# Hybrid decoder layer on 8 cores: the first two steps' input projections taken together, quarter by quarter of x

## The chip, the cores and the metric

One Trainium2 chip, 8 of its cores, one launch. Every core computes 64 of the 512 tokens; nothing is exchanged. The metric is the device time in microseconds (us) of the slowest core.

A core has TensorE (PE: matrix products, accumulated in PSUM), VectorE (DVE), ScalarE (ACT), GpSimd (POOL) and SyncE (SP, which here only issues transfers). All transfers go from main memory to the on-chip memory (SBUF) or back over 16 DMA engines per core.

## The reference, cut to what matters

A layer of three parts, each with a residual and a norm: a mixer (an RG-LRU branch beside a convolution branch), cross-attention and a PEER expert block. The change lies in the first piece of the mixer:

```
proj = x @ w_in + b_in
xr, gr, ca, cg, g_rnn, g_conf = jnp.split(proj, IN_SPLITS, axis=-1)
xr = _causal_dwconv(xr, rnn_conv_w, rnn_conv_b)
h = _rg_lru(xr, rnn_w_a, rnn_b_a, rnn_w_x, rnn_b_x, rnn_lambda)   # scan over all tokens
c = ca * jax.nn.sigmoid(cg)
```

The scan needs `xr` of all 512 tokens, so each core computes the `xr` column of the projection for a window of 512 tokens that ends with its own 64. The other five projections are computed for its own tokens (and a halo of 32).

## The kernel before

**Tiling.** x of the window comes transposed as four quarters `xw` 0 to 3 (each 128 x 2048, 1 MB: 4 blocks of 128 features by 512 tokens). Weights come in tiles of the same size, 1 MB. All tiles pass through a ring of 7 buffers in SBUF, in one order, `load_order()` (L131): SP issues tile after tile and, before each, waits until the buffer's last tile has been used (L324 to L338).

**Exact products.** The `xr` products are done in a fast mode on split numbers. ACT rounds a quarter of x to `x_hi` (L846), DVE makes the rest, `x_lo` (L1116); the same for the weights, `w_hi` in two halves by `w_his` (ACT, L780) and `w_lo` by `w_los` (DVE, L1008). For each of 16 blocks of features PE then does three products, `w_hi*x_hi`, `w_hi*x_lo`, `w_lo*x_hi` (L460 to L462), 48 in all, into one PSUM bank (`xr_bank`, bank 0).

**Steps.** A loop over c = 0 to 15 (L499) takes one block of 128 `xr` features each. In step c, PE does `xr(c, 0)` and `xr(c, 1)` (48 products), then the tiles of `SLOTS[c]`, products with the other weights ("window tiles" `cg0`, `ca0`, ... at L430 and L434 are 24 small products each; others are L417). In the middle of the tiles stands `lru_gates(c)`, six products of the gates (L472 to L474). Step 0 has 3 window tiles (gates after the second), step 1 has 7 (gates after the fourth), step 2 has 8 tiles.

**The chain of the LRU in a step.** The last `xr` product counts `xr_half`; DVE adds bias and mask (`lru_padded`, L1036, mark `xp`), ACT does the first tap of the convolution (L815), DVE the other three (L1046), ACT and DVE split the result (L819, L1053, mark `xc_lo`), PE does `lru_gates(c)`, ACT and DVE do the gates, the root (L837) and the scan, and DVE stores the own tokens (L1098, mark `own`). `xr(c)` may begin only when `xp` of c-1 is read out of the bank and `w_lo` of c is made. `w_his(c+1)` and `w_los(c+1)` stand in step c on ACT and DVE, behind the convolution.

**Rows of biases.** `load_row` (L304) on ACT loads the biases of the window tiles in 6 small transfers each; ACT issues 12 of them, `b_cg0` into `residual` and `b_ca0` into `work` (`gfm`), at the head of its step 0 (L857 to L859). They are first needed in step 3.

## Time and profile before

| what | us |
|---|---|
| three timed runs | 1167.9, 1188.69, 1166.56; median 1167.9 |
| the profiled execution | 1165.44 |
| its span on the slowest core (7) | 1163.6 |
| spans of all cores | 1156.1 to 1163.6 |
| PE / DVE / ACT / POOL busy (core 7) | 946.5 / 518.0 / 212.4 / 129.3 |
| moved on core 7 | 376.26 MB, mean 323 GB/s |

The span runs from the first to the last instruction of a core; the profiled execution's own time is 1.84 us longer. All times inside the trace are counted from the start of the span of core 7. "Releaser" in a row (`<-`) is what ended the idle time before an instruction. The mean busy share of the 16 DMA engines is given per stretch; 1.00 means that none of them had a pause.

### The profile page before, as it was taken

Reading aid. Unit: us, or ns where it says so; the run is one execution under the profiler, and the core shown is the slowest. Engines: PE = TensorE matmul, PEld = TensorE weight load, DVE = VectorE, ACT = ScalarE, POOL = GpSimd, SP = SyncE. Lnnn points to the kernel's source line nnn. Section 1 sums busy time; section 2 is a strip of 40 time slices with the busy share of each in tenths; the row PEclk is TensorE's granted clock in tenths of the full one; section 3 lists DMA queues with packets and bytes.
Section 4 is the critical chain, followed back from the end, with each engine's and each line's share of the span. In section 5 each row is a group of like instructions: output and inputs, shape, how many; then the busy total and the mean of one; then the engine's idle time right before and its main releaser. Section 6 shows DMA issues by size and latency. Waiting matters only on the chain.

```text
span 1163.6 us, 11506 instructions; the slowest of 8 cores (1156.1 to 1163.6 us)
## 1 busy us (share of the span) xinstructions
PE 946.5 (81%) x4712; PEld 448.6 (39%) x4712; DVE 518.0 (45%) x899; ACT 212.4 (18%) x285; POOL 129.3 (11%) x148
## 2 busy tenths in 40 slices
PE   4799999999889999898679996825999768666665
PEld 3455455555445556333126531712434322111111
DVE  4334478778774743401001000489999870000001
ACT  4334133433234553300001100110000000000000
POOL 1000000000000000000000010042334322322310
PEclk9999999999999999898999999766555658999999
DMA  9998799999999989999999999899999999999996
GB/s 261 314 320 276 240 327 330 335 331 333 339 323 348 311 291 311 321 349 345 335 347 340 335 342 339 271 324 345 344 320 347 344 326 343 345 331 340 346 327 239
DMA packets 54852, 376.26 MB, mean 323 GB/s; under 512 B 6392, under 2 KB 7032, under 8 KB 10000
## 3 DMA queue, kind: packets, MB, share of 16 engines
q1 hardware_dynamic: 33328, 235.80, 60.4%
q0 software_dynamic: 18432, 134.23, 33.9%
q10 hardware_dynamic: 3040, 5.51, 1.8%
q8 instruction: 37, 0.61, 0.2%
q14 instruction: 15, 0.12, 0.0%
HBM read 373.94 MB, written 0.52 MB: 322 GB/s over the span
## 4 chain that ended last, share of the span: by engine, by line
DMA 40%; PE 37%; DVE 12%; issue 7%; ACT 3%; ACTq 1%; SPq 0%; POOL 0%; DVEq 0%; POOLq 0%
DMA ring<-d_peer_v,expert_rows 16%; PE psum L417 8%; DMA ring<-d_peer_u,expert_rows 6%; PE psum L460 4%; PE psum L461 4%; PE psum L462 4%; PE psum L430 4%; DMA ring<-d_cg 3%; DMA ring<-d_k 3%; DMA ring<-d_xo 3%; DMA ring<-d_q 3%; DMA ring<-d_mix 2%; PE psum L646 2%; DVE work L1407 2%; DMA ring<-d_rnn 2%
## 5 line engine op out<-in xcount | busy, mean ns | idle before, releaser
L767 PE MATMUL psum<-ring,act_spread 128*64 128x512 f32 x512 | 124.7, 612 | 64.5 <-DMA ring<-d_peer_v,expert_rows 64.5
L750 PE MATMUL psum<-x_rows,pick_row 128*128 128x512 f32 x256 | 140.9, 681 | 22.6 <-DVE work L1407 22.2
L1407 DVE SCALAR_TENSOR_TENSOR work<-ring,psum 128x1024 f32<-128x1024 f32 x128 | 148.0, 1218 | 13.1 <-DMA ring<-d_peer_u,expert_rows 11.5
L460 PE MATMUL psum<-x_hi,w_hi 128*128 128x512 f32 x256 | 103.1, 403 | 16.0 <-DVE w_lo L1008 14.1
L417 PE MATMUL psum<-ring,work 128*64 128x512 f32 x384 | 92.8, 622 | 25.4 <-DMA ring<-d_xo 10.7
L1246 DVE SCALAR_TENSOR_TENSOR residual<-residual,psum 128x1024 f32<-128x1024 f32 x3 | 3.7, 1221 | 244.8 <-PE psum L767 194.3
L461 PE MATMUL psum<-x_lo,w_hi 128*128 128x512 f32 x256 | 101.1, 395 | 0.0
L462 PE MATMUL psum<-x_hi,w_lo 128*128 128x512 f32 x256 | 101.0, 395 | 0.0
L750 PEld LDWEIGHTS psum<-x_rows,pick_row 128*128 128x128 f32 x256 | 62.4, 301 | 100.0 <-DVE work L1407 98.4
L417 PE MATMUL psum<-ring,x_window 128*64 128x512 f32 x384 | 87.5, 598 | 10.1 <-DMA ring<-d_gconf 6.3
L767 PEld LDWEIGHTS psum<-ring,act_spread 128*64 128x64 f32 x512 | 32.2, 138 | 157.5 <-DMA ring<-d_peer_v,expert_rows 109.0
L405 POOL DMA_INDIRECT ring<-d_peer_u,expert_rows x64 | 60.6, 946 | 172.0 <-DVE work L1407 95.1
L386 POOL MEMSET act_spread<- 128x4096 f32 x1 | 3.5, 3512 | 658.7 <-DVE work L1109 658.7
L405 POOL DMA_INDIRECT ring<-d_peer_v,expert_rows x64 | 59.9, 936 | 137.9 <-PE psum L767 105.3
L430 PE MATMUL psum<-ring,x_window 128*32 128x512 f32 x512 | 67.9, 602 | 5.5 <-DMA ring<-d_cg 5.4
L460 PEld LDWEIGHTS psum<-x_hi,w_hi 128*128 128x128 f32 x256 | 49.0, 191 | 37.8 <-DVE w_lo L1008 14.1
L417 PEld LDWEIGHTS psum<-ring,work 128*64 128x64 f32 x384 | 27.3, 142 | 86.4 <-issue 41.8
L462 PEld LDWEIGHTS psum<-x_hi,w_lo 128*128 128x128 f32 x256 | 48.8, 191 | 10.6
L461 PEld LDWEIGHTS psum<-x_lo,w_hi 128*128 128x128 f32 x256 | 48.9, 191 | 9.7
L1036 DVE SCALAR_TENSOR_TENSOR lru_padded<-psum,vec,mask 128x512 f32<-128x512 f32 x16 | 12.0, 750 | 90.0 <-PE psum L462 88.3
L912 ACT ACTIVATE work<-residual,stat 128x1024 f32<-128x1024 f32 x3 | 3.5, 1151 | 256.6 <-DVE stat L1230 256.6
L417 PEld LDWEIGHTS psum<-ring,x_window 128*64 128x64 f32 x384 | 26.2, 136 | 62.5 <-issue 45.9
(226 smaller groups left out, 1047.3 us busy)
## 6 DMA issues: line engine op xcount, KB each, us to landing
ring<-d_xr SPq DMA_DIRECT2D x16, 1024.0 KB, 14.6
ring<-d_cg SPq DMA_DIRECT2D x16, 1024.0 KB, 17.9
ring<-d_ca SPq DMA_DIRECT2D x16, 1024.0 KB, 13.9
ring<-d_gr SPq DMA_DIRECT2D x16, 1024.0 KB, 10.8
ring<-d_grnn SPq DMA_DIRECT2D x16, 1024.0 KB, 12.0
ring<-d_gconf SPq DMA_DIRECT2D x16, 1024.0 KB, 17.4
ring<-d_rnn SPq DMA_DIRECT2D x16, 1024.0 KB, 16.1
ring<-d_cfo SPq DMA_DIRECT2D x16, 1024.0 KB, 10.3
```

The source lines that it names most:

```text
L405: pool.indirect_dma_start(ring[g % SLOTS_ALL][:, :], None, dram["peer_u" if g < OWN else "peer_v"], bass.IndirectOffsetOnAxis(ap=rows[:, t ...
L417: ins = pe.matmul(psum[k * OWN:(k + 1) * OWN, 2 * p + b, :], lhs_k, tile(t)[:, k * w + b * BANK:k * w + (b + 1) * BANK], start=first, stop ...
L430: pe.matmul(win_own[t[0][:2]][to:to + HALO, :], own, tile(t)[:, r * HALF + b * BANK:r * HALF + (b + 1) * BANK], start=k == 0, stop=k == KC ...
L460: pe.matmul(xr_bank, wh, xh, start=kk == 0, stop=False)
L461: pe.matmul(xr_bank, wh, xl, start=False, stop=False)
L462: ins = pe.matmul(xr_bank, wl, xh, start=False, stop=kk == KC - 1)
L646: ins = pe.matmul(psum[k * OWN:(k + 1) * OWN, g, :], pm_t[:, g * D + c * P + k * OWN:g * D + c * P + (k + 1) * OWN], tile(t)[:, q * HALF + ...
L750: ins = pe.matmul(psum[:, 2 + 2 * (i % 3) + b, :], pick[:, t * QUAD:(t + PARTS) * QUAD], x_rows[:, k * HALF + b * BANK:k * HALF + (b + 1) ...
L767: ins = pe.matmul(psum[k * OWN:(k + 1) * OWN, b, :], spread[:, n * OWN:(n + 1) * OWN], ring[g % SLOTS_ALL][:, k * HALF + b * BANK:k * HALF ...
L1036: dve.scalar_tensor_tensor(xp[:, RNN_K - 1:], xr_bank, col("b_xr", c), mask[:, :], ALU.add, ALU.mult).then_inc(V.sem, V.mark(f"xp{c}"))
L1246: dve.scalar_tensor_tensor(xres[:, :], xres[:, :], ALPHA, pair(p), ALU.mult, ALU.add, accum_out=stat[:, 0:1]).then_inc(V.sem, V.mark(f"{na ...
L1407: dve.scalar_tensor_tensor(junk[k][:, :], ring[t % SLOTS_ALL][:, k * HALF:(k + 1) * HALF], 1.0, pair(1 + i % 3), ALU.mult, ALU.mult, accum ...
```

## The change

- `load_order`: the first loads are now `xr` 0, `xw` 0, `xr` 1, `xw` 1, 2, 3 (before: `xw` 0, `xr` 0, `xw` 1, 2, 3, and `xr` 1 behind the second window tile). From `cg0` 2 on the order is the same.
- PE takes steps 0 and 1 together: for each quarter of x the 12 products of step 0, then the 12 of step 1. Step 1 accumulates in bank 6.
- Step 1's weights are split into two own tensors, `w_first_hi` and `w_first_lo` (`w1_hi`, `w1_lo`), which lie in the memory of `work` 0 to 2 and `residual`, not used until later. So `w_his(1)` and `w_los(1)` need not wait for products of step 0; they stand between the first two quarters of x on ACT and DVE.
- Since `residual` and `work` are now in use until `xr` of both steps is done, the 12 row loads on ACT move from the head of step 0 to the head of step 1, behind `xr_half` 4.
- DVE's `lru_first(0)` waits for the third count of `xr_half` (both halves of step 0).
- `consts` is loaded behind `cg0` 2 instead of behind `xr` 1.

No instruction is added or removed.

```
 def load_order():
-    order = [("xw", 0), ("xr", 0), ("xw", 1), ("xw", 2), ("xw", 3)]
+    order = [("xr", 0), ("xw", 0), ("xr", 1), ("xw", 1), ("xw", 2), ("xw", 3)]
...
-            if i == 1 and c + 1 < KC:
+            if i == 1 and 1 < c + 1 < KC and c:
                 order.append(("xr", c + 1))
...
+        with ExitStack() as early:
+            w1_hi, w1_lo = (sb(f"w_first_{n}", [P, D], F32R, early) for n in ("hi", "lo"))
         tm = [sb(f"work{i}", [P, HALF]) for i in range(3)]
         xres = sb("residual", [P, HALF])
...
-        xr_bank = psum[:, 0, :]
+        xr_bank = [psum[:, 6 if c == 1 else 0, :] for c in range(KC)]
+        def halves_of(c, s):
+            if c == 1:
+                return w1_hi[:, s * HALF:(s + 1) * HALF], w1_lo[:, s * HALF:(s + 1) * HALF]
+            return w_hi[s][:, :], w_lo[s][:, :]
...
-                def xr(c, s):
-                    if c:
-                        pe.wait_ge(V.sem, V.at(f"xp{c - 1}"))
-                    pe.wait_ge(w_lo_made, 2 * c + s + 1)
+                def xr(c, part):
+                    half, k0 = part // 2, part % 2 * HK // 2
+                    if c < 2:
+                        pe.wait_ge(x_lo_made, part + 1)
+                    elif part == 0:
+                        pe.wait_ge(V.sem, V.at(f"xp{c - 1}"))
+                    pe.wait_ge(w_lo_made, 2 * c + half + 1)
...
                 for c in range(KC):
-                    xr(c, 0)
-                    xr(c, 1)
                     if c == 0:
+                        for part in range(4):
+                            xr(0, part)
+                            xr(1, part)
                         pe.wait_ge(x96_made, 4)
+                    elif c > 1:
+                        for part in range(4):
+                            xr(c, part)
...
                 for q in range(4):
+                    if q < 2:
+                        w_his(q, 0)
+                        w_his(q, 1)
                     in_ring(act, ("xw", q))
                     act.activation(x_hi[:, q * D:(q + 1) * D], tile(("xw", q))[:, :], ACT.Copy).then_inc(x_hi_made, 1)
-                    if q == 0:
-                        for s in range(2):
-                            w_his(0, s)
...
-                    if c == 0:
+                    if c == 1:
+                        act.wait_ge(xr_half, 4)
                         load_row(act, "b_cg0", xres)
                         load_row(act, "b_ca0", gfm)
...
-                    if c + 1 < KC:
+                    if 0 < c < KC - 1:
                         w_his(c + 1, 0)
                         w_his(c + 1, 1)
...
-                    dve.wait_ge(xr_half, 2 * c + 2)
+                    dve.wait_ge(xr_half, 3 if c == 0 else 2 * c + 2)
```

What SP issues first, before the change (ring buffers `ring`, sources `d_...`):

```order
L338 DMA ring<-d_xw 128x2048
L338 DMA ring<-d_xr 128x2048
L338 DMA ring<-d_xw 128x2048 x3
L343 DMA vec<-d_vecs 128x704
L344 DMA mask<-d_mask 128x512
L345 DMA lru_gates<-d_gates_w 128x512
L338 DMA ring<-d_cg 128x2048 x2
L338 DMA ring<-d_xr 128x2048
L347 DMA consts<-d_consts 128x640
L338 DMA ring<-d_cg 128x2048 x3
```

And with the change:

```order
L346 DMA ring<-d_xr 128x2048
L346 DMA ring<-d_xw 128x2048
L346 DMA ring<-d_xr 128x2048
L346 DMA ring<-d_xw 128x2048 x3
L351 DMA vec<-d_vecs 128x704
L352 DMA mask<-d_mask 128x512
L353 DMA lru_gates<-d_gates_w 128x512
L346 DMA ring<-d_cg 128x2048 x3
L355 DMA consts<-d_consts 128x640
L346 DMA ring<-d_cg 128x2048 x2
```

`xr` 1 has moved ahead of three quarters of x, of the small loads and of two window tiles; from the fourth window tile on nothing differs.

What ACT does from the second quarter of x to the middle of step 0, before the change (the `w_hi` row at the end is step 1's, the `DMA` rows are the row loads):

```order
L846 ACTIVATE x_hi<-ring 128x2048 x3
L852 ACTIVATE softplus<-softplus 128x16
L854 ACT_TABLE_LOAD
L854 ACTIVATE softplus<-softplus 128x16
L312 DMA residual<-d_rows 64x512 x2
L312 DMA residual<-d_rows 32x256 x4
L312 DMA work<-d_rows 64x512 x2
L312 DMA work<-d_rows 32x256 x4
L815 ACTIVATE lru_conv<-lru_padded,vec 128x512
L804 ACTIVATE lru_gates_hi<-lru_gates 128x256
L819 ACTIVATE lru_conv_hi<-lru_conv 128x512
L780 ACTIVATE w_hi<-ring 128x1024 x2
```

And with the change, first from the start to the splitting of step 0's convolution:

```order
L795 ACTIVATE w_hi<-ring 128x1024 x2
L864 ACTIVATE x_hi<-ring 128x2048
L795 ACTIVATE w_first_hi<-ring 128x1024 x2
L864 ACTIVATE x_hi<-ring 128x2048 x3
L867 ACTIVATE softplus<-softplus 128x16
L869 ACT_TABLE_LOAD
L869 ACTIVATE softplus<-softplus 128x16
L830 ACTIVATE lru_conv<-lru_padded,vec 128x512
L819 ACTIVATE lru_gates_hi<-lru_gates 128x256
L834 ACTIVATE lru_conv_hi<-lru_conv 128x512
```

then behind it, from the last gate of step 0 on:

```order
L849 ACTIVATE lru_a<-lru_la,decay 128x512
L852 ACT_TABLE_LOAD
L852 ACTIVATE lru_root<-lru_root 128x512
L320 DMA residual<-d_rows 64x512 x2
L320 DMA residual<-d_rows 32x256 x4
L320 DMA work<-d_rows 64x512 x2
L320 DMA work<-d_rows 32x256 x4
L830 ACTIVATE lru_conv<-lru_padded,vec 128x512
```

The splitting of step 1's weights has moved to the start, and the 12 row loads from ahead of the first convolution of step 0 to ahead of that of step 1, behind the root of step 0.

## Rows read from the trace of the kernel before

**Rows 1.** First line of the page.
```profile
span 1163.6 us, 11506 instructions; the slowest of 8 cores (1156.1 to 1163.6 us)
```

**Rows 2.** Busy time by stage, core 7: stretch, length, engines, PEclk, DMA share, GB/s.
```profile
90.00:120.00 30.00, 30.00 (x255) 15.40 (x254) 13.33 (x19) 12.20 (x15) 0.00 (x0) 1.00 0.85 281
120.00:150.00 30.00, 28.57 (x252) 13.00 (x251) 16.87 (x24) 7.37 (x12) 0.00 (x0) 1.00 0.78 235
150.00:390.00 240.00, 226.36 (x1202) 122.11 (x1201) 178.64 (x243) 84.32 (x109) 0.00 (x0) 1.00 1.00 334
```

**Rows 3.** Chain that ended last, 0 to 160 us: start, length in us, what.
```profile
15.23 28.97 DMA ring<-d_cg
...
59.78 1.00 PE psum L430 x8
...
71.82 1.00 PE psum L430 x8
...
79.69 0.43 PE psum L460
...
90.80 1.00 PE psum L430 x8
```

**Rows 4.** Timeline of the start, ACT and DVE: start, busy us, engine, line, operation.
```profile
7.69 1.91 ACT L846 ACTIVATE x_hi<-ring 128x2048 fp32r<-128x2048 f32 x1 [5.65 <-DMA ring<-d_xw]
...
11.75 2.01 ACT L780 ACTIVATE w_hi<-ring 128x1024 fp32r<-128x1024 f32 x2 [2.15 <-DMA ring<-d_xr]
...
12.84 2.36 DVE L1008 TENSOR_TENSOR w_lo<-ring,w_hi 128x1024 fp32r<-128x1024 f32 x2 [0.92 <-ACT w_hi L780]
...
14.36 1.92 ACT L846 ACTIVATE x_hi<-ring 128x2048 fp32r<-128x2048 f32 x1 [0.60 <-DMA ring<-d_xw]
...
16.30 2.29 DVE L1116 TENSOR_TENSOR x_lo<-ring,x_hi 128x2048 fp32r<-128x2048 f32 x1 [1.10 <-ACT x_hi L846]
...
19.14 1.92 ACT L846 ACTIVATE x_hi<-ring 128x2048 fp32r<-128x2048 f32 x1 [2.87 <-DMA ring<-d_xw]
```

**Rows 5.** The same timeline, PE, to 30 us.
```profile
14.12 0.79 PE L460 MATMUL psum<-x_hi,w_hi 128*128 128x512 f32 x1 [14.12 <-DVE w_lo L1008]
...
23.53 0.47 PE L460 MATMUL psum<-x_hi,w_hi 128*128 128x512 f32 x1 [1.88 <-DVE x_lo L1116]
...
25.18 0.63 PE L460 MATMUL psum<-x_hi,w_hi 128*128 128x512 f32 x1
...
28.17 0.40 PE L461 MATMUL psum<-x_lo,w_hi 128*128 128x512 f32 x1
```

**Rows 6.** Timeline of PE, 36 to 50 us.
```profile
38.60 0.47 PE L472 MATMUL psum<-lru_conv_hi,lru_gates_hi 128*128 128x512 f32 x1 [2.12 <-DVE lru_conv_lo L1053]
...
44.24 1.06 PE L430 MATMUL psum<-ring,x_window 128*32 128x512 f32 x8 [4.01 <-DMA ring<-d_cg]
```

**Rows 7.** Timeline of ACT and its DMA queue (ACTq), 25 to 160 us.
```profile
26.56 1.18 ACTq L312 DMA_DIRECT2D residual<-d_rows  x2
...
33.81 0.82 ACT L815 ACTIVATE lru_conv<-lru_padded,vec 128x512 f32<-128x512 f32 x1 [6.05 <-issue]
...
60.60 0.82 ACT L815 ACTIVATE lru_conv<-lru_padded,vec 128x512 f32<-128x512 f32 x1 [14.31 <-DVE lru_padded L1036]
...
75.41 0.35 ACTq L808 DMA_DIRECT2D lru_gates<-d_gates_w  x1
```

**Rows 8.** Timeline of DVE, 25 to 160 us.
```profile
64.56 0.69 DVE L1053 TENSOR_TENSOR lru_conv_lo<-lru_conv,lru_conv_hi 128x512 fp32r<-128x512 f32 x1 [0.36 <-ACT lru_conv_hi L819]
...
79.22 0.20 DVE L1098 COPY h_own<-lru_la 128x64 f32<-128x64 f32 x1
```

**Rows 9.** Windows counted from zero: what had been moved by then (GB/s times us).
```profile
0.00:44.20 44.20, 22.01 (x118) 14.17 (x118) 21.98 (x31) 20.69 (x21) 4.67 (x10) 0.96 0.95 273
...
0.00:60.00 60.00, 37.77 (x202) 24.57 (x206) 24.54 (x35) 22.76 (x23) 4.67 (x10) 0.94 0.96 290
0.00:70.00 70.00, 47.77 (x326) 28.47 (x326) 30.75 (x42) 27.70 (x29) 4.67 (x10) 0.95 0.96 292
```

More of the change, by code:

```diff
@@ L345, in _ @@
                         sp.dma_start(gw[:, :], dram["gates_w"][0]).then_inc(gw_in, 16)
-                    if t == ("xr", 1):
+                    if t == ("cg0", 2):
                         sp.dma_start(consts[:, :], dram["consts"]).then_inc(const_in, 16)
@@ L776, in w_his @@
                     in_ring(act, ("xr", c))
-                    if c:
+                    if c > 1:
                         act.wait_ge(xr_half, 2 * c + s - 1)
-                    act.activation(w_hi[s][:, :], tile(("xr", c))[:, s * HALF:(s + 1) * HALF], ACT.Copy)\
+                    act.activation(halves_of(c, s)[0], tile(("xr", c))[:, s * HALF:(s + 1) * HALF], ACT.Copy)\
                        .then_inc(w_hi_made, 1)
@@ L1007, in w_los @@
                     dve.wait_ge(w_hi_made, 2 * c + s + 1)
-                    dve.tensor_tensor(w_lo[s][:, :], tile(("xr", c))[:, s * HALF:(s + 1) * HALF],
-                                      w_hi[s][:, :].bitcast(F32), ALU.subtract).then_inc(w_lo_made, 1)
+                    hi, lo = halves_of(c, s)
+                    dve.tensor_tensor(lo, tile(("xr", c))[:, s * HALF:(s + 1) * HALF], hi.bitcast(F32), ALU.subtract).then_inc(w_lo_made, 1)
                 def window_gate(k):
@@ L1114, in _ @@
                 for q in range(4):
+                    if q < 2:
+                        w_los(q, 0)
+                        w_los(q, 1)
                     dve.wait_ge(x_hi_made, q + 1)
```

25 lines of the change are left out of this document (11 added, 14 removed).

## The prediction

> **What bounds the kernel now.** The page gives the span, 1163.6 us on core 7 [rows 1]; the profiled execution took 1165.44 us, and the median of the timed runs is 1167.9, 2.5 us more. The sum below is made in this trace, and the gain is taken off the median.
>
> Next I read the busy times by stage [rows 2]. From 150 to 390 us the transfers have no pause (share 1.00) and PE works 226 of 240 us: both are full, and neither can be moved ahead alone. Just before, in 90 to 120 and 120 to 150 us, PE is full or nearly so (30.00 and 28.57 us of 30), while the transfers have a share of 0.85 and 0.78 only. That is 4.5 and 6.6 us, 11.1 us together, in which the DMA engines stood still because the ring's buffers were not free. There PE is the bound, and whatever PE is earlier at 90 us can be passed on to the transfers, up to 11.1 us.
>
> So the question is how early PE comes out of the start. The chain of waits [rows 3] shows PE without a gap from 44 us on: window tiles, `xr` of step 1 (to 59.78), 4 tiles and the gates (to 71.82), 3 tiles (to 79.69), `xr` of step 2 (to 90.80). Ahead of 44 us it has four stops, to be read in the timeline: 14.12 us until the first product [rows 5], 1.88 us for a quarter of x [rows 5], 2.12 us for the gates and 4.01 us for the third window tile, `cg0` 2 [rows 6]. The mark I compare is the start of `xr` of step 2, at 79.69 us.
>
> Prices from the same rows: 48 `xr` products take 90.80 - 79.69 = 11.1 us, 0.231 each; a window tile 7.87/3 = 2.62 us; the gates 71.82 - 59.78 - 4 x 2.62 = 1.6 us. Seven products from 25.18 to 28.17 take 2.99 us, 0.427 each [rows 5]: PE on the lower of its two clock levels (1.2 GHz), after a stop of 1.88 us. Such a stretch costs 7 x 0.196 = 1.4 us.
>
> **The start, step by step.** The loads keep their slots and change places. Before, the first four 1 MB tiles that ACT waited for landed at 7.69, 11.75, 14.36 and 19.14 us, since ACT began on each then [rows 4]. Now these are `xr` 0, `xw` 0, `xr` 1, `xw` 1. A quarter of x costs ACT 1.92 and DVE 2.29 us, the weights of a step 2.01 and 2.36 us [rows 4]. So `w_lo` of step 0 is ready at 11.2; `x_lo` 0 at 11.75 + 1.92 + 2.29 + 0.1 = 16.1; step 1's `w_lo` half at 17.3; `x_lo` 1 at 19.14 + 4.3 = 23.4. PE starts at 16.1, 2 us later than before. The first quarter, 24 products, lasts 24 x 0.231 + 1.4 (low clock at the start) = 6.9 us, to 23.0: `x_lo` 1 is there at 23.4, and of the 1.88 us stop 0.4 is left. From then on PE has 5.5 us of work for each quarter, more than the 4.3 us of splitting, so x is no longer waited for: 72 x 0.231 = 16.6, and both steps' `xr` end at 40.0. Step 0's ends 12 products earlier, at 37.2.
>
> Before, the same two `xr`, 3 tiles and a gate were done at 59.78. Now: two tiles to 45.2. Are the gates ready? Before, the low half of the convolution was done at 64.56 + 0.69 = 65.25 [rows 8], 5.5 us behind the end of `xr`; 37.2 + 5.5 = 42.7, so yes, and the stop of 2.12 us is gone, as the row loads no longer stand in front (they held ACT from 26.56 to 33.81, 7.2 us, and its row names 6.05 us of "issue" [rows 7]). Gates to 46.8. `cg0` 2 landed at 44.24, and the same number of bytes is ahead of it now, so the 4.01 us stop is gone too. It ends at 49.4: 10.4 us ahead of 59.78.
>
> **What is late next: the row loads.** They are costed where they stand now. ACT issues them when step 0's root has been sent off; the gates' load of step 1 shows that moment at 75.41 [rows 7], 3.6 us behind the end of the gates at 71.82. So 46.8 + 3.6 = 50.4, and 7.2 us of issuing, to 57.6. Behind them on ACT are the first tap of step 1's convolution and the splitting of step 2's weights; DVE waits for both, and PE waits for the convolution at the gates. Without the loads that tap would wait for `xp` 1, which DVE does behind the scan of step 0: 79.22 + 0.20 - 71.82 = 7.6 us behind the gates [rows 8], and 0.8 for itself, so 55.2. The loads cost 2.4 us there. From the tap (60.60, [rows 7]) to the low half (65.25) it is 4.65: the gates of step 1 can start at 62.3. PE is there at 49.4 + 4 x 2.62 = 59.9 and waits 2.4 us. Then 1.6 + 7.87: start of `xr` 2 at 71.8, 7.9 us ahead.
>
> **The transfers set a second bound.** A tile is 1.049 MB; `vecs`, mask, gates and `consts` are 1.21 MB, the rows 0.79. Bytes in order up to `cg0` 2 are 9 x 1.049 + 1.21 = 10.65 MB; when it landed, 273 GB/s x 44.2 us = 12.07 MB had been moved [rows 9]. So a tile lands when 1.42 MB more than its place have gone by (0.79 of them the rows, which another queue issues). `cg0` 6 is the 14th tile: 17.3 MB, reached at 59.7 us (60 us: 17.4 MB [rows 9]); PE wants it at 57.3, which is the same stop as that for the gates. `ca0` 1, the last tile of step 1, is the 17th: 17.83 + 1.21 + 1.42 = 20.46 MB, at 70.0 us (292 GB/s x 70 us = 20.4 MB [rows 9]). With its own 2.62 us `xr` 2 starts at 72.6, 7.1 us ahead. As a stop of over 2 us is left, I allow for a low stretch of clock, 1.4 us. Part of it hides behind the wait for the next tile; I take 0.6: 73.2, or 6.5 us ahead. Bounds: 74.0 (5.7) and 71.8 (7.9).
>
> The Trainium skill (DMA: Bandwidth & Descriptors, section "Issuing engines are not separate DMA queues") has ACT's and SP's transfers interleave on the same 16 engines and says that a second issuing engine saves only issue time; the 1.42 MB agree. If the rows did cost the tiles nothing, `ca0` 1 would be there 2.4 us sooner, and the 7.9 would hold.
>
> **On to the end.** With PE 6.5 us ahead, buffers come free 6.5 us sooner. The transfers were saturated to 90 us, so they take it up in the pauses behind: 6.5 of the 11.1 us [rows 2]. From 150 us on both streams are shifted alike, and everything later waits for one of them. Sum: 1167.9 - 6.5 = 1161.4, say 1161 us. The edits left cost nothing: bank 6 is written by no one until `xr` 1 has been read; `consts` is first used in step 3; the order of the rounding on ACT and DVE is in the sum.
>
> **Rivals.**
> *Swallowed, chance 0.2.* The transfers cannot take it up: SP issues in order and stops at a buffer that frees with the splitting of the next step's weights, so its pauses have a cause beside PE. Then PE meets empty buffers at 150 us and the gain is 0 to 3 us: 1165 to 1168. For it: shares of 1.00 for 240 us, and that at 70 us the ring is only about one tile ahead of PE. Against: those splittings hang on `xp`, hence on PE, and move with it.
>
> *More, chance 0.1.* Tiles land by their place alone and the row loads go out while DVE is busy anyway; the stop in step 1 shrinks to nothing, 9 to 11 us ahead: 1157 to 1159. Against: PE would be as fast as the loads, and the 1.42 MB of lag.
>
> *Slower, chance 0.08: the clock.* PE starts the 96 products at the low level, and quarters that land late make small stops between the groups. If each brings back the lower level, the 96 take 96 x 0.427 = 41 us, to 57 instead of 40. Then the gates of step 0 end at 64, those of step 1 can start at 79.5, and `xr` 2 starts near 89: 9 us behind, 1177. It decides from where the stretch loses 7 us, 36 of the 96 products. For it: the stop of 1.88 us that was followed by 3 us at 0.427 [rows 5]. Against: the quarters arrive faster than PE now needs them. The Trainium skill (TensorE: Matmul & The Clock Gate, section "HAM oscillation — how this bites in real kernels") describes this loop: an engine that stops for a transfer between short bursts falls back to half rate each time. The trace agrees for one stop.
>
> **How the numbers follow.** The forecast (5 to 8.5 us ahead, 1159 to 1163.5) has 0.62. Range: from the fast rival's far end less 1 us between executions, 1156, to no gain, 1168.5; it leaves out about 0.1. About 2% (23 us) is what a measurement can tell from no change; the start has only 22 us of stops on PE in all (14.12 + 1.88 + 2.12 + 4.01), so faster by over 2% gets 0.01, slower 0.02, within 0.97.
>
> **What would show it.** Right: first product at 16, no stop between groups of 12, `xr` of both steps done at 40; the 12 row loads from 50 to 58 with ACT's first tap behind them; a stop of about 2 us ahead of step 1's gates or of `cg0` 6; `xr` 2 at 72 to 74; share in 90 to 150 us up to about 0.93. Wrong: a first product after 18, low clock beyond 20 us, tiles of step 1 waited for by 3 us or more, or a mark at 73 with an unchanged end.

## The result: slower on the slowest core, though the start went as planned

| what | before | changed |
|---|---|---|
| median of the timed runs, us | 1178.3 (n 4) | 1192.36 (n 4) |
| lowest and highest | 1166.56, 1193.65 | 1189.25, 1212.48 |
| the profiled execution | 1165.44 | 1191.93 |
| its span, slowest core | 1163.6 (core 7) | 1190.1 (core 6) |
| its span, fastest core | 1156.1 | 1154.9 |

The ratio changed to before is 1.0187, interval 1.0144 to 1.0231: 22 us slower, where 1161 us, in 1156 to 1168.5, was predicted. The interval is clear of 1, but it doesn't settle whether the loss is over 2%. The ratio is made of the fast executions of each kernel alone (1166.56 and 1167.9 of before; 1188.81 and 1189.39 of the changed one, taken beside the four in the table), and so isn't the quotient of the medians. The cores have to be read one by one here, because in both kernels some pairs of cores get less clock in some executions; that is what this section turns on. In all six executions of the changed kernel at least three of the four pairs of cores end at 1183 us or later and the rest by 1163, so the profiled one is typical. A fourth run of before, 1193.65, has moved its median from the 1167.9 that the forecast was taken from to 1178.3.

The page of the changed kernel, its first line and four rows of the 40 slices (29.75 us each), against [rows 1]:

```profile
span 1190.1 us, 11495 instructions; the slowest of 8 cores (1154.9 to 1190.1 us)
...
PE   5989999999889999899989997735999768666664
...
PEclk9988888899999999977788999866555558999999
DMA  9999687989999979999999999989999999999995
GB/s 270 330 319 316 190 285 241 308 303 340 330 337 339 327 254 292 326 341 344 334 338 345 335 341 339 287 284 342 336 336 337 333 341 330 340 334 340 339 336 206
```

PE is full in slices 4 to 8 (9 tenths), at 8 tenths of the clock, and the transfers fall to 190, 285 and 241 GB/s in slices 5 to 7 (119 to 208 us). In [rows 2] they moved 235 GB/s from 120 to 150 us and 334 behind it. The view of the cores:

```profile
core 0: 1162.0 us, clock 0.899
core 1: 1154.9 us, clock 0.895
core 2: 1185.1 us, clock 0.878
core 3: 1178.7 us, clock 0.911
core 4: 1183.9 us, clock 0.876
core 5: 1177.9 us, clock 0.881
core 6: 1190.1 us, clock 0.848
core 7: 1188.5 us, clock 0.890
```

Two groups with nothing between: cores 0 and 1 at 1155 to 1162, the other six at 1178 to 1190. Each even core stands with the odd one behind it.

**The opening, core 6.** PE's timeline (start, busy us, line; the counterpart of [rows 5]):

```profile
14.38 0.79 PE L470 MATMUL psum<-x_hi,w_hi 128*128 128x512 f32 x1 [14.38 <-DVE x_lo L1135]
14.97 0.63 PE L471 MATMUL psum<-x_lo,w_hi 128*128 128x512 f32 x1
...
19.67 0.63 PE L470 MATMUL psum<-x_hi,w_first_hi 128*128 128x512 f32 x1
20.09 0.46 PE L471 MATMUL psum<-x_lo,w_first_hi 128*128 128x512 f32 x1
20.39 0.39 PE L472 MATMUL psum<-x_hi,w_first_lo 128*128 128x512 f32 x1
20.62 0.40 PE L470 MATMUL psum<-x_hi,w_first_hi 128*128 128x512 f32 x1
```

PE's waits to 130 us, and the chain that ended last, 39 to 73 us (the counterpart of [rows 3]):

```profile
PE psum L470 <- DVE x_lo L1135: 14.4, 1, 14.4
PE psum L483 <- DVE lru_conv_lo L1069: 3.4, 1, 3.4
```

```profile
39.44 0.99 PE psum L438 x8
...
61.98 0.70 DVE lru_conv_lo L1069
...
64.40 0.99 PE psum L438 x8
...
68.41 0.86 PE psum L438 x8
...
71.10 1.05 PE psum L438 x8
...
72.67 0.48 PE psum L470
```

Both steps' `xr` are done at 39.44 (predicted 40.0), of the stops in [rows 5, 6] only the wait for the first quarter of x is left, and one of 3.4 us is new, at the gates of step 1 (predicted 2.4). `xr` of step 2 starts at 72.67, where [rows 3] has 79.69. That is 7.0 us between core 6 and before's core 7; before's core 6 was itself 1.0 us ahead of its core 7 (DVE's mark of step 2, below, at 89.81 against 90.84), so like for like some 6 us are gained.

ACT and its queue (the counterpart of [rows 7]) show the row loads in their new place:

```profile
49.91 1.20 ACTq L320 DMA_DIRECT2D residual<-d_rows  x2
...
51.14 3.12 ACTq L320 DMA_DIRECT2D residual<-d_rows  x4
54.30 3.63 ACTq L320 DMA_DIRECT2D work<-d_rows  x6
58.03 0.81 ACT L830 ACTIVATE lru_conv<-lru_padded,vec 128x512 f32<-128x512 f32 x1 [6.34 <-issue]
```

The 12 issues hold ACT from 49.91 to 57.93, with step 0's root (0.6 us of ACT) between them, and the tap of step 1 follows at once.

**Where it was lost.** In the chain above, eight products of a window tile take 0.86 us at 68.41 and 1.05 us from 71.10 on. The busy time by stretch (columns as in [rows 2]) for core 6:

```profile
60.00:90.00 30.00, 27.23 (x198) 16.28 (x202) 11.74 (x17) 10.06 (x13) 0.00 (x0) 0.88 0.98 318
90.00:120.00 30.00, 30.00 (x209) 15.13 (x202) 10.31 (x16) 11.07 (x13) 0.00 (x0) 0.81 0.93 314
120.00:150.00 30.00, 30.00 (x220) 13.12 (x223) 14.90 (x21) 5.90 (x9) 0.00 (x0) 0.81 0.67 192
...
210.00:240.00 30.00, 30.00 (x162) 15.41 (x155) 21.33 (x31) 9.26 (x11) 0.00 (x0) 0.85 0.96 313
240.00:270.00 30.00, 30.00 (x139) 16.14 (x138) 20.53 (x29) 10.12 (x15) 0.00 (x0) 1.00 0.91 304
```

and for core 1 of the same execution:

```profile
90.00:120.00 30.00, 30.00 (x220) 16.09 (x214) 11.88 (x17) 11.76 (x15) 0.00 (x0) 1.00 0.94 311
120.00:150.00 30.00, 30.00 (x260) 16.20 (x257) 20.73 (x30) 8.55 (x12) 0.00 (x0) 1.00 0.89 265
150.00:390.00 240.00, 229.67 (x1209) 123.62 (x1209) 178.27 (x242) 88.14 (x114) 0.00 (x0) 0.99 1.00 338
```

On core 6 the granted clock is 0.81 from 71 to 233 us. On core 1 it is 1.00 there, and the transfers' share of 0.85 and 0.78 in [rows 2] (0.83 and 0.75 on before's own core 1) has risen to 0.94 and 0.89: here they took the gain up, as predicted. DVE reads `xr` out of the bank at these times in step 2 and step 7, core 1 first:

```profile
85.07 0.75 DVE L1052 SCALAR_TENSOR_TENSOR lru_padded<-psum,vec,mask 128x512 f32<-128x512 f32 x1 [12.30 <-PE psum L472]
...
246.77 0.75 DVE L1052 SCALAR_TENSOR_TENSOR lru_padded<-psum,vec,mask 128x512 f32<-128x512 f32 x1 [6.19 <-PE psum L472]
```

and core 6:

```profile
85.53 0.75 DVE L1052 SCALAR_TENSOR_TENSOR lru_padded<-psum,vec,mask 128x512 f32<-128x512 f32 x1 [12.82 <-PE psum L472]
...
271.30 0.75 DVE L1052 SCALAR_TENSOR_TENSOR lru_padded<-psum,vec,mask 128x512 f32<-128x512 f32 x1 [6.17 <-PE psum L472]
```

161.7 us between the two marks on core 1, 185.8 on core 6: the stretch costs 24.1 us. In the profile of before the marks are 91.88 and 254.78 on core 1, 89.81 and 251.53 on core 6, and no core has such a stretch. So core 1 is 6.8 and 8.0 us ahead of before, core 6 first 4.3 ahead and then 19.8 behind. Cores 2 to 7 all have the stretch; on all six there are 185.5 to 185.9 us between the marks, where before has 161.7 to 163.4 on its eight cores. Their spans are 16 to 35 us above those of cores 0 and 1, and the slowest core is the metric.

Core 0, the other one without the stretch, kept nothing. In step 2 it is only 2.9 us ahead of before (83.41 against 86.28; before's core 0 was early itself, as it had no wait for a window tile), and in step 7 it is 3.8 behind (251.73 against 247.98). Between them PE waits 3.8 us for a window tile, up to 140.90 us, and works at a grant of 0.50 behind it:

```profile
130.00:135.00 5.00, 5.00 (x68) 2.08 (x64) 3.60 (x4) 3.16 (x4) 0.00 (x0) 1.00 0.20 28
...
140.00:145.00 5.00, 4.10 (x24) 1.19 (x28) 4.80 (x8) 1.93 (x3) 0.00 (x0) 0.50 0.99 292
```

The transfers' share is 0.20 ahead of the wait, where SP waits 14.4 us (12.1 on core 1) for a buffer that frees with DVE's `w_lo`. That is what the prediction's rival *Swallowed* describes, on one core.

### The profile page after: what moved, and what is told of

It reads as the page before. It is cut to its first block, busy times and chain, and to the rows that moved or that the text cites. A ratio compares the mean times of both kernels' runs of the same rounds, so it can differ in the third digit from the quotient of the medians.

```text
span 1190.1 us, 11495 instructions; the slowest of 8 cores (1154.9 to 1190.1 us)
## 1 busy us (share of the span) xinstructions
PE 995.5 (84%) x4712; PEld 469.2 (39%) x4712; DVE 517.9 (44%) x899; ACT 212.1 (18%) x285; POOL 128.7 (11%) x148
## 4 chain that ended last, share of the span: by engine, by line
PE 43%; DMA 34%; DVE 12%; issue 7%; ACT 3%; ACTq 1%; SPq 0%; POOL 0%; DVEq 0%; POOLq 0%
DMA ring<-d_peer_v,expert_rows 16%; PE psum L425 11%; DMA ring<-d_peer_u,expert_rows 6%; PE psum L438 5%; PE psum L470 4%; PE psum L472 4%; PE psum L471 4%; DMA ring<-d_k 3%; DMA ring<-d_xo 2%; DMA ring<-d_q 2%; PE psum L661 2%; PE psum L442 2%; DMA ring<-d_gconf 2%; DMA ring<-d_rnn 2%; DVE work L1423 2%
## 5 line engine op out<-in xcount | busy, mean ns | idle before, releaser
L1423 DVE SCALAR_TENSOR_TENSOR work<-ring,psum 128x1024 f32<-128x1024 f32 x128 | 148.1, 1217 | 13.5 <-DMA ring<-d_peer_u,expert_rows 12.1
L425 PE MATMUL psum<-ring,work 128*64 128x512 f32 x384 | 103.5, 697 | 12.5 <-DMA ring<-d_xo 7.4
L470 PE MATMUL psum<-x_hi,w_hi 128*128 128x512 f32 x240 | 99.3, 414 | 14.4 <-DVE x_lo L1135 14.4
L1262 DVE SCALAR_TENSOR_TENSOR residual<-residual,psum 128x1024 f32<-128x1024 f32 x3 | 3.7, 1220 | 241.8 <-PE psum L782 197.7
L425 PE MATMUL psum<-ring,x_window 128*64 128x512 f32 x384 | 93.3, 634 | 8.1 <-DMA ring<-d_gconf 5.7
L471 PE MATMUL psum<-x_lo,w_hi 128*128 128x512 f32 x240 | 97.5, 406 | 0.0
L472 PE MATMUL psum<-x_hi,w_lo 128*128 128x512 f32 x240 | 97.5, 406 | 0.0
L438 PE MATMUL psum<-ring,x_window 128*32 128x512 f32 x512 | 76.0, 669 | 0.0
L425 PEld LDWEIGHTS psum<-ring,work 128*64 128x64 f32 x384 | 31.9, 156 | 78.8 <-issue 54.7
L470 PEld LDWEIGHTS psum<-x_hi,w_hi 128*128 128x128 f32 x240 | 47.7, 199 | 35.8 <-DVE x_lo L1135 14.4
```

Source lines behind the costliest of these rows:

```text
L425: ins = pe.matmul(psum[k * OWN:(k + 1) * OWN, 2 * p + b, :], lhs_k, tile(t)[:, k * w + b * BANK:k * w + (b + 1) * BANK], start=first, stop ...
L438: pe.matmul(win_own[t[0][:2]][to:to + HALO, :], own, tile(t)[:, r * HALF + b * BANK:r * HALF + (b + 1) * BANK], start=k == 0, stop=k == KC ...
L470: pe.matmul(xr_bank[c], wh, xh, start=kk == 0, stop=False)
L471: pe.matmul(xr_bank[c], wh, xl, start=False, stop=False)
L472: ins = pe.matmul(xr_bank[c], wl, xh, start=False, stop=kk == KC - 1)
L1423: dve.scalar_tensor_tensor(junk[k][:, :], ring[t % SLOTS_ALL][:, k * HALF:(k + 1) * HALF], 1.0, pair(1 + i % 3), ALU.mult, ALU.mult, accum ...
```

## The experiments

Below, a *hit* pair is a pair of cores (0/1, 2/3, 4/5, 6/7) of which one has a span over 1172.5 us. In the first result and in sets 2, 3 and 5, whose median spans of the two kinds of pair lie over 20 us apart, this tells the pairs with a 0.81 stretch from those without (it can be a later one: pair 0/1 of `a_longstop` has its first from 329 us on). "Before" is always run on the same chip, in the same set.

### Set 1: which part of the change costs time

PE's order alone undone (`e1_serial`), one stop after the 96 products (`e2_stop`), and the row loads a step later, in the changed kernel (`e3_rows_later`) and in before (`e4_before_rows_later`):

```
 e1_serial
                         for part in range(4):
                             xr(0, part)
+                        for part in range(4):
                             xr(1, part)
 e2_stop, behind the 96 products
+                        pe.wait_ge(V.sem, V.at("xc_lo0"))
 e3_rows_later
-                    if c == 1:
+                    if c == 2:
                         act.wait_ge(xr_half, 4)
 e4_before_rows_later
-                    if c == 0:
+                    if c == 2:
                         load_row(act, "b_cg0", xres)
```

> The changed kernel with the PE order alone undone: all four quarters of step 0's xr, then all four of step 1's; loads, splitting and memory as changed. PE then waits for the quarters again (about 2.2, 0.7 and 0.2 us between 19 and 28 us) and ends both xr near 41.5 instead of 39.4 us. Theory 1 (the granted clock of 0.81 from about 70 to 225 us on cores 2 to 7, which costs 20 us and more, is brought on by PE working without stops in its first 60 us): some cores or all stay at 1.00, time 1160 to 1180. Theory 2 (the low clock comes from something else in the change: the load order, the tensors' places, the second bank): 0.81 stays on six cores, 1187 to 1192. Theory 3 (a state of the chip that happened to fall on these runs): before and this kernel both show it or both don't.

> The changed kernel with one stop more: behind both xr, PE waits for the split convolution of step 0 (near 42.3 us), so it stands still for about 3 us at 39.4 us. Theory 1: a stop in the dense stretch takes away the low clock from 70 us on, wholly or on some cores; as the stop falls where the tiles would be waited for later, most of the gain at 72 us is kept: 1160 to 1168 if the clock stays at 1.00 everywhere. Theory 2: 0.81 stays, 1188 to 1193.

> The changed kernel with the 12 row loads issued at the head of step 2 instead of step 1, where ACT has nothing to do. The stop of PE at 59.5 us (3.4 us on core 6) shrinks to about 0.5 us plus waits for tiles. Theory 1: PE is denser still, so 0.81 stays on six cores or comes to all eight, and begins no later; time 1185 to 1200. The prediction's second step (the row loads cost 2.4 us at the gates of step 1, the loads of tiles then bound): xr of step 2 starts 0 to 1.5 us sooner on cores 0 and 1. Theory 3: no low clock, about 1160.

> The kernel before with the 12 row loads at the head of step 2. PE's stop of 2.1 us at 36.5 us goes (the third window tile is still waited for). Theory 1 with stops counting in sum: little changes, the 4 us wait for the tile becomes up to 6 us, no low clock, 1164 to 1169. Theory 2: the same. If the low clock comes here too, even these stops were needed.

| kernel | median us | ratio to before (median 1186.6, n 31) |
|---|---|---|
| e1_serial | 1182.25 | 0.9973 [0.9946, 1.0] |
| e2_stop | 1186.16 | 0.9995 [0.9973, 1.0016] |
| e3_rows_later | 1181.98 | 0.9963 [0.9941, 0.9986] |
| e4_before_rows_later | 1183.39 | 0.9986 [0.9957, 1.0015] |

None is slower, not even the kernels that differ from the changed one by a line or two, and every median lies outside the ranges that the theories gave. The changed kernel itself was not run in this set, so the set doesn't say what it costs on this chip. The surprise lay in the profiles: on this chip the clock did not have one long stretch but many short falls, to the same 0.81, for 22 us at a time at most. Over some 400 us from PE's start they add up to between 67 us (pair 0/1) and 227 us (pair 6/7), and `e4_before_rows_later`, which is before but for the row loads, has as many (67 to 201) as the relatives of the changed kernel. Before was not profiled here; it was at 1186.6 instead of 1178.3. The theory that a part of the code costs 22 us on any chip fell for the parts that these kernels keep. In `e2_stop` the added stop was there, 2.5 us on PE. `e3_rows_later` showed one thing that stands apart from the clock: with the row loads a step later, PE's only wait up to 130 us is that for x,

```profile
PE psum L470 <- DVE x_lo L1135: 15.3, 1, 15.3
```

and it is ahead of before by 0.37%, which `e1_serial` nearly is too (0.27%, with an interval that ends at 1.0), where `e4_before_rows_later` gets no gain that can be told from none. No tile is waited for either, although PE comes to the tiles of step 1 without its stop of 3.4 us.

### Set 2: both kernels again, and PE's stops

On the same chip as set 1, some time later: the kernels as they are (`r_before`, `r_after`), before with its stops of step 0 filled by 35 unused products (`b_filled`), and the changed one with a long stop, PE waiting for `xp` 1 ahead of `cg0` 2 (`a_longstop`):

```
 b_filled
+                            if kk == 8:
+                                fill(9)
                             pe.wait_ge(x_lo_made, kk // 4 + 1)
...
                 def lru_gates(c):
+                    if c == 0:
+                        fill(9)
...
                     ins.then_inc(E.sem, E.mark(f"gates{c}"))
+                    if c == 0:
+                        fill(17)
 a_longstop
+                        if t == ("cg0", 2):
+                            pe.wait_ge(V.sem, V.at("xp1"))
```

> The kernel before, unchanged, profiled beside the changed one on the same chip, since the four kernels of the first set and the kernel before had granted clocks of 0.85 to 0.96 over their whole length and 1186 us, where the profile of before that was shown had 1.00 up to 500 us and 1165. Theory 1 (the chips differ in how much PE work they grant; a chip with room grants 1.00 until the work is too dense) and theory 3 (chance) alike: as before on this chip, 1165 to 1168 or near 1186.

> The changed kernel, unchanged. Theory 1: if before has 1.00 here, 0.81 for about 155 us on six cores, ratio 1.015 to 1.023; if before has 0.85 to 0.96 here, no further drop, and the gain of the start shows in part, ratio 0.993 to 1.000. Theory 2 (something of the change other than PE's density): 0.81 from 70 us on either chip, ratio 1.015 to 1.023.

> The kernel before with PE's stops in step 0 filled by products that no one uses: 9 in front of the third quarter of x, 9 in front of the gates, 17 behind them, each 0.23 us, into a bank that is free (bank 7), from x_hi alone; the output is the same. The order of loads, the memory and all waits stay. The filling is as long as the stops, so the path is not longer by more than 1 to 2 us. Theory 1: the same low clock as in the changed kernel on a chip where before has 1.00, 15 to 25 us slower; on a chip where the clock is below 1.00 already, -1 to +4 us. Theory 2 and 3: 1.00 as before, 0 to 2 us slower.

> The changed kernel, with PE standing still ahead of the third window tile until DVE has read step 1's xr (from about 46.5 to 54.5 us, 8 us). The gain of the start is given up nearly whole: the start of xr of step 2 near 79 instead of 72 us on a core at 1.00. Theory 1: no 0.81 on any core, so it equals before within 3 us and is faster than the changed kernel by 20 us where before has 1.00. Theory 2: 0.81 stays and it is the slowest of all, 1195 or more.

| kernel | median us (n) | pairs hit |
|---|---|---|
| before | 1206.09 (7), as `r_before` 1188.58 (2) | 15 of 36 |
| r_after | 1204.66 (5) | 18 of 20 |
| b_filled | 1202.33 (4) | 9 of 16 |
| a_longstop | 1202.87 (4) | 16 of 16 |

Before can have the stretch too. Core 2 of `r_before` by stretches:

```profile
60.00:70.00 10.00, 10.00 (x120) 3.88 (x116) 6.27 (x8) 4.94 (x6) 0.00 (x0) 0.95 0.98 321
70.00:230.00 160.00, 160.00 (x1110) 81.87 (x1102) 82.60 (x117) 42.08 (x55) 0.00 (x0) 0.81 0.79 255
230.00:390.00 160.00, 147.89 (x654) 77.28 (x652) 113.90 (x157) 58.22 (x77) 0.00 (x0) 1.00 1.00 330
```

Its cores 2 and 3 have spans of 1192.0 and 1186.8, the other six 1157.7 to 1169.0. So the stretch doesn't need the new code; the new code gets it on more pairs. A stop doesn't keep it away: `a_longstop` has

```profile
PE psum L438 <- DVE lru_padded L1054: 8.3, 1, 8.3
```

ahead of 54 us, and all its pairs were hit, three of them from 62 to 65 us on, which is earlier than in `r_after` (70 to 71). `b_filled`, with the stops of step 0 cut to 2 us or less, stands between before and changed, but 9 of 16 isn't told apart from 15 of 36. That stops on PE protect before was my theory here; it fell for stops behind 39 us and isn't shown for earlier ones.

### Set 3: is it PE's work or the launch that sets the time of the fall

The changed kernel again (`f_after`); PE's order undone (`f_serial`, the edit of `e1_serial`); the first product held until all of x is split (`f_delay`); and two of three products of steps 0 and 1 left out (`f_less`):

```
 f_delay
+                        pe.wait_ge(x_lo_made, 4)
                         for part in range(4):
 f_less
+                        if c < 2:
+                            ins = pe.matmul(xr_bank[c], wh, xh, start=kk == 0, stop=kk == KC - 1)
+                            continue
```

> The changed kernel unchanged, for comparison in the same set. The granted clock of 0.81 from about 70 to 230 us falls on pairs of cores (0 and 1, 2 and 3, 4 and 5, 6 and 7) at once; a pair without it ends near 1150 to 1168 us, a pair with it at 1176 or more. So far it fell on 37 of 44 pairs in 11 executions of the changed kernel and on 15 of 36 in 9 of the kernel before. If that is its property: 80 to 100% of the pairs again, before 30 to 50%. If it was chance: equal shares.

> The changed kernel with PE's order alone undone: step 0's xr on all four quarters, then step 1's. Stops between the quarters (about 3 us in sum) are back, but 96 products are still done by about 41 us. Theory 1a (it is the absence of stops that brings the low clock): the share of pairs hit falls to that of before, 30 to 50%. Theory 1b (it is how many of the xr products, which fill the whole array, are done in the first 40 to 45 us: 96 against 48 before; stops don't matter, as the long stop of 8 us showed): 80 to 100%. Theory 2 (memory or loads, not PE's work): 80 to 100% too.

> The changed kernel with PE's first product held until all of x is split (27.6 instead of 14.4 us on core 6); the 96 products then run without a stop to about 51 us. Theory 1a and 1b: the low clock comes all the same, on 80 to 100% of the pairs, and begins later by up to 12 us (near 80 us). If instead its start is tied to the launch, it begins at 65 to 75 us as before. Theory 2: unchanged share and start.

> The changed kernel with only w_hi*x_hi in the xr of steps 0 and 1: the products w_hi*x_lo and w_lo*x_hi of these two steps are left out, 64 of 96. All transfers, splits, waits and memory stay. PE's first 40 us then hold 32 products. Theory 1a and 1b: the share of pairs hit falls to that of before or under it, 0 to 40%, and the time to 1155 to 1165 where no pair is hit (PE is up to 14 us ahead at 40 us, which the waits for tiles take back in part). Theory 2: 80 to 100% of pairs, 1185 or more.

| kernel | median us (n) | ratio to before | pairs hit | first 0.81 stretch begins at |
|---|---|---|---|---|
| before | 1209.57 (33) | | 85 of 132 | |
| f_after | 1204.8 (11) | 0.9928 [0.9881, 0.9975] | 44 of 44 | 72 to 74 us, pair 0/1 92 |
| f_serial | 1207.05 (13) | 0.9999 [0.995, 1.0048] | 50 of 52 | 74 to 77 |
| f_delay | 1213.26 (11) | 1.0025 [0.9928, 1.0123] | 41 of 44 | 84 to 86, pair 0/1 104 |
| f_less | 1200.21 (12) | | 44 of 48 | 87 to 89; pair 6/7 has none before 520 |

The last column is read from one profile of each kernel, in pieces of 1 us.

On this chip before was hit nearly as a rule and often twice (its lowest execution is 1168.16, its highest 1233.91), and the same change that measured 1.0187 on the first chip measures 0.9928. The two ratios don't compare the same things: here all but one of 33 executions of before have a pair hit, so the 0.9928 is made of executions that are hit in both kernels. The lowest execution of each, 1168.16 and 1189.12, are 1.018 apart, as on the first chip.

`f_delay` starts PE at 28.2 us, 13 later than the rest, and the fall comes 12 us later, on pair 0/1 as well; `f_less`, with loads, memory and ACT's and DVE's order unchanged and 64 products less, has it 15 us later on pairs 2/3 and 4/5, but 3 us earlier on pair 0/1 (88 against 92). Core 2 of `f_after`, `f_delay` and `f_less`:

```profile
70.00:75.00 5.00, 5.00 (x55) 1.97 (x48) 2.11 (x3) 0.67 (x2) 0.00 (x0) 0.90 0.93 321
75.00:80.00 5.00, 5.00 (x21) 4.16 (x20) 0.00 (x0) 0.00 (x0) 0.00 (x0) 0.81 1.03 297
```

```profile
80.00:85.00 5.00, 5.00 (x65) 1.89 (x55) 2.61 (x3) 2.99 (x4) 0.00 (x0) 0.97 1.04 344
85.00:90.00 5.00, 5.00 (x20) 4.16 (x21) 0.20 (x1) 0.00 (x0) 0.00 (x0) 0.81 0.97 283
```

```profile
85.00:90.00 5.00, 5.00 (x64) 1.87 (x60) 3.96 (x5) 3.82 (x4) 0.00 (x0) 0.94 0.96 336
90.00:95.00 5.00, 5.00 (x42) 2.18 (x38) 0.24 (x1) 0.96 (x2) 0.00 (x0) 0.81 1.00 336
```

So the time of the fall isn't fixed to the launch: it moves with PE's start. It isn't set by the amount of PE's work alone, as `a_longstop` and `r_before` (68 us) have it earlier than `r_after` with less work done by then.

The share of pairs does not fall with less work at the start, and it does not fall when the two `xr` are taken one after the other: neither tells what raises it. In the first 70 us PE is busy for 40 to 43 us in `f_delay` and 42 to 46 in `f_less`, against 46 to 52 in the three profiles of before (taken on other chips) and 51 to 53 in `f_after`. Yet they were hit on 41 of 44 and 44 of 48 pairs, before on 85 of 132. So a denser PE in the opening isn't by itself what raises the share.

### Set 4: the change with PE's order of before, and before with a later start

`g_seq` keeps the new order of loads, the early splitting, the memory and bank 6, and gives PE the order of before; `g_nostop` is `e3_rows_later`, `g_fill` is `b_filled`, and `g_hold` is before with the first product held until all of x is split:

```
 g_seq
-                    if c == 0:
-                        for part in range(4):
-                            xr(0, part)
-                            xr(1, part)
-                        pe.wait_ge(x96_made, 4)
-                    elif c > 1:
-                        for part in range(4):
-                            xr(c, part)
+                    for part in range(4):
+                        xr(c, part)
+                    if c == 0:
+                        pe.wait_ge(x96_made, 4)
...
-                    if c == 1:
+                    if c == 2:
                         act.wait_ge(xr_half, 4)
...
-                    dve.wait_ge(xr_half, 3 if c == 0 else 2 * c + 2)
+                    dve.wait_ge(xr_half, 2 * c + 2)
 g_hold
+                    if c == 0:
+                        pe.wait_ge(x_lo_made, 4)
                     for k in range(HK):
```

> The changed kernel with PE's order of before: xr of step 0, the tiles of step 0 with the gates between them, then xr of step 1. Load order, early splitting, the tensors in unused memory and the second bank stay as changed; the row loads stand at the head of step 2. Cause A (PE's work in the first 60 to 70 us brings the clock of 0.81 on more pairs of cores): the share of pairs hit falls to that of the kernel before in the same set (64% in the last one). Cause B (loads, memory or bank): 90 to 100% as with the changed kernel.

> The kernel before with its stops in step 0 filled by 35 unused products (as in b_filled, which had 9 of 16 pairs hit in 4 executions, too few to tell). Cause A: share of pairs over that of before by 20 points or more. Cause B and cause C (it is not the amount of work but a stop of PE and the return to full speed behind it that sets the low clock off): share as before or, by C, under it, since two stops are gone.

> The changed kernel with the row loads at the head of step 2, so that PE has no stop of 3 us ahead of the gates of step 1. Cause A: 90 to 100% of pairs, from 65 to 75 us. Cause C: fewer pairs, or from a later time than 70 us.

> The kernel before with PE's first product held until all of x is split, so that its xr of step 0 lies from about 26 to 38 us and all behind it is some 6 us later. Cause A: less work in the first 60 to 70 us, so the share of pairs falls under that of before, by 10 to 30 points, and the median is lower although the start is 5 us longer: 1175 to 1205 against 1209. Otherwise: equal share, 4 to 6 us slower than before.

| kernel | median us | ratio to before (1180.99, n 9) | median span of all cores |
|---|---|---|---|
| before | 1180.99 | | 1171.8 |
| g_nostop | 1177.62 | 0.9985 [0.9957, 1.0013] | 1167.3 |
| g_seq | 1178.83 | 0.9985 [0.9958, 1.0011] | 1170.0 |
| g_fill | 1181.6 | 1.0024 [0.9992, 1.0055] | 1173.9 |
| g_hold | 1187.34 | 1.0041 [1.001, 1.0073] | 1176.2 |

The last column leaves out three executions over 1220 us (two of before, one of `g_hold`), each with a pair 39 us or more above the rest. In the four profiles no core has a stretch of 0.81 up to 500 us, only falls to 0.50 of 3 to 7 us, so what I wanted to count (pairs hit) did not occur. What the set shows instead is the change, without the stop of its row loads, where the clock takes hardly any part. Core 1 of `g_nostop`:

```profile
120.00:150.00 30.00, 29.79 (x266) 16.43 (x262) 20.69 (x29) 8.26 (x11) 0.00 (x0) 1.00 0.93 294
70.00:230.00 160.00, 159.79 (x1159) 84.34 (x1158) 105.47 (x150) 53.19 (x70) 0.00 (x0) 1.00 0.98 322
```

Over all cores the median span is 4.5 us below before, of which 1.8 come with `g_seq` and 2.7 more with PE's new order; holding PE's start costs 4.4. With 5 executions of each, the steps of 2 to 3 us are indications. The slowest core shows less, 0.15% with an interval over 1, and the same for `g_seq`.

The marks say more. Step 2's is at 79.1 to 83.3 us on the eight cores of `g_nostop`, step 7's at 241.2 to 246.9; in the profile of before they are at 84.6 to 91.9 and 248.0 to 254.8, on another chip. So with the row loads out of the way the means are 7.9 and 6.7 us ahead, and all waits for tiles up to 130 us together are at most 1.7 us on a core.

### Set 5: before and changed once more

No edit: `h_before` and `h_after` are the two kernels, on one more chip, for the count.

> The kernel before, unchanged, with a profile on the chip on which the changed one is profiled in the same set. The chips so far were of three kinds: no low clock up to 500 us (1166 to 1181 us), 0.81 in stretches of about 155 us on pairs of cores (1189 to 1240), and short falls spread over the whole run (1186). Marks to be read: the first operation of DVE in step 2 (lru_padded) at 84 to 92 us and in step 7 at 247 to 254 us where the clock is at 1.00, 20 us later in step 7 on a core with a stretch of 0.81 from 70 us on.

> The changed kernel, unchanged, beside h_before. Cause A (PE's work in the opening, on a chip that reacts to it): on a chip of the first kind the mark of step 2 is 4 to 8 us sooner and that of step 7 too, and the time 2 to 7 us less; on the second kind more pairs of cores than in h_before have the stretch from 70 us on. Cause B (loads, memory, bank): 0.81 from 70 us on on any chip.

`h_before` 1191.42 (n 10), the other runs of before 1192.1 (n 15), `h_after` 1191.72 (n 6). Pairs hit: 33 of 100 against 19 of 24. `h_before` against the same kernel gave 1.0098 [1.0031, 1.0166]: an interval that leaves out 1 for no edit, so the interval doesn't hold what the clock adds. On the cores of `h_before` the mark of step 7 is at 247.7 to 253.3 us without the stretch and at 274.8 and 278.2 on the two with it, as expected.

Over all sets in which the early stretches occur:

| | before | changed |
|---|---|---|
| pairs hit, sets 2, 3, 5 and the first result (changed alone) | 133 of 268 | 100 of 112 |
| median span of pairs not hit, first result (before: its profile) | 1162.1 (4 pairs) | 1160.9 (5 pairs) |
| the same, set 2 | 1165.5 | 1161.3 (2 pairs) |
| the same, set 5 | 1164.1 | 1160.4 (5 pairs) |
| median span of pairs hit, set 2 | 1188.7 | 1187.5 |
| the same, set 3 | 1192.5 | 1190.3 |
| the same, set 5 | 1189.5 | 1187.8 |

A pair's span is that of its slower core. Like against like, the change is 1 to 4 us faster on pairs that are not hit (few pairs of the changed kernel, so a rough figure) and 1 to 2 us on pairs that are. What makes it slower is that pairs move from the first kind to the second, 23 to 27 us up. How much that costs depends on how often before has a launch with no pair hit: two of four on the first chip (1166.56, 1167.9), one of 33 in set 3. Hence 1.0187 here and 0.9928 there.

## Why the prediction was wrong

**Start of PE, 16.1.** It was 14.38. The first 14 products or so went at the lower clock level, 1.2 GHz: they start 0.427 us apart from 14.97 to 19.67 and 0.23 apart from 20.39 on (the grant column has 1.00 for these us all the same, so ahead of its first change it isn't to be trusted). That is some 14 x 0.196 = 2.7 us, where I took 1.4 from the stop in [rows 5]. The two misses nearly cancel: 39.44 for 40.0 is in part luck.

**No stop between the quarters; stops of 1.88, 2.12 and 4.01 us gone.** Right; the view of PE's waits has none of them.

**Row loads from 50.4 to 57.6, a stop of 2.4 us at the gates of step 1.** Right, 49.91 to 57.93 and 3.4 us: issues and root together took 8.0 instead of 7.2. `e3_rows_later` removes the stop by removing them from there.

**"The transfers set a second bound", `xr` 2 at 73.2.** It was at 72.67, but not by that way. No core of the changed kernel waits for a tile up to 130 us: the gates' stop set the time (64.40 behind the gates, then three tiles, the last 1.6 us at the lower grant). With the stop gone, `g_nostop`, on another chip, has its mark of step 2 at 79.09 us on core 1, 6.0 us ahead of 85.07 in the changed kernel (the mark follows the start of `xr` 2 by 11.2 us, so that is near 68), and still hardly waits for tiles. A bound at 72.6 isn't there, so that the number fits is luck.

**"The transfers take it up in the pauses behind."** Right on core 1, where the grant stays: 0.94 and 0.89, 6.8 us ahead in step 2 and 8.0 in step 7. Wrong on core 0, where it stays too: 2.9 us ahead, then 3.8 behind, by a wait for a tile.

**"From 150 us on both streams are shifted alike, and everything later waits for one of them."** This is the step that failed. It took for granted that PE keeps the clock that the profile of before showed, 1.00 in all of [rows 2]. On six of eight cores it got 0.81 for 161 to 163 us, in just the stage in which PE is full and can make nothing good: 24.1 us, 3.7 times the forecast gain of 6.5. In the same rows PE works 226 of 240 us; a bound of that kind scales with the clock, and I had priced its share of time only. The forecast also fell short in a smaller point. It took the gain from the slowest core, 7, and the new start brings all cores to nearly one time (DVE's mark of step 1 at 53.7 to 54.5 us, before 53.6 to 60.9), so the earlier ones gain less. At the end core 1 kept its 8.0 us and core 0 ended 5.9 us later than before, as the rival *Swallowed* had it; over pairs that are not hit 1 to 4 us remain.

**The slower rival** had the clock as its cause, but put it in the 96 products, from small stops and at the half level, with 1177 as the time. From 20.39 to 60 us core 6 is at 1.00, and PE doesn't stop between the groups. The loss lay elsewhere, from 71 us on, and at another level. At 0.08 its chance was also far too low for a cost that takes hold of a bound stage.

The grant reads 0.81 in every piece of the stretch, down to pieces of 1 us; in the chain the `xr` products there are 0.26 us apart, and sixteen products of a window tile take 1.57 us (71.10 to 72.67) for 1.29. So beside the levels of the first products, 0.427 and 0.23 us apart, there is a third. The Trainium skill (TensorE: Matmul & The Clock Gate, section "Seeing it yourself") has it, as a current limit that takes a whole die to 13/16 of the clock and holds it there while the load lasts. The trace agrees on the level, 0.81. On the other two points the measurements differ, and they decide: in `r_before` cores 2 and 3 had the stretch while 0 and 1, on the same die, stayed at 1.00, and on core 6 of the changed kernel it ended at 233 us, while PE was busy for 30.00 of 30 us before and behind (210 to 270).

**What stays open.** What raises the share of pairs hit from a half to nine tenths isn't settled. Taking the two `xr` quarter by quarter doesn't do it (`f_serial` 50 of 52), nor do the 64 products, the missing stops after 39 us or a denser PE in the first 70 us (`f_delay`, `f_less`). What is left, and was not tried by itself on a chip with stretches, are the order of loads, the early splitting and the memory, and that step 1's `xr` stand ahead of the tiles of step 0 (`g_seq`, which undoes that, ran on the chip without stretches). Why pairs of cores share the fall, and what ends it after about 160 us, no run tells. No version beats both kernels beyond doubt: `e3_rows_later` was ahead of before on one chip (0.9963) and, run again as `g_nostop`, gave 0.9985 with 1 in its interval; neither was run beside the changed kernel.

## What to carry to other kernels

A gain worked out at the start of a kernel is worth what the later, bound stage leaves of it: ask of that stage not only which engine is full but at what clock, and price the case that the clock isn't kept. Where the metric is the slowest of eight cores, read every core of a profile before a ratio; a change that moves a few cores from one kind of run to the other outweighs some microseconds of gain on all. And a ratio from one chip, even with an interval clear of 1, need not hold on the next: the same kernel gave 1.0098 against itself. Last, a gain read on the slowest core is not the gain of the others, as core 0 shows here.

## What the runs showed of the hardware

- A grant of 0.81 that lasts 159 to 166 us and then returns to 1.00: from 71 to 73 until 233 to 235 us on cores 2 to 7 of the changed kernel, 68 to 229 on cores 2 and 3 of `r_before`; it costs this kernel 24 us. More can follow: pair 0/1 of `f_after` has it from 92 to 252 and from 310 to 468, with a fall to the half level inside.
- It takes both cores of a pair, which start and end within 1 to 2 us of each other, and can leave the other pairs at 1.00 (`r_before`).
- Its start moves with PE's: 12 us later for a start 13 us later.
- Chips differ, and one differs with time: the chip of set 1 showed short falls to 0.81, of at most 22 us (before 1186.6) and later, in set 2, the long stretches; two more had these, before being hit in 33 to 64 pairs of 100; the chip of set 4 had no stretch before 500 us in its profiles (before 1180.99).
- 12 small transfers of rows take ACT 7.2 us to issue in before, 0.6 each, and 8.0 here, with 0.6 us of a root between them.
